# Output projections: who makes the low weights of the third and fourth ordinary tile, and when ScalarE rounds the fourth

### What does this kernel compute?

```python
def rmsnorm(x, g): ...
# each of the two layers:
h = rmsnorm(x, norm_g)
proj = jnp.einsum('btd,de->bte', h, w_in)            # input projection
...                                                  # layer 0: pooling mixer + mLSTM; layer 1: sparse attention
y = jnp.einsum('bte,ed->btd', mixed, w_out)          # output projection, 2048 x 2048
return x + y, ...
```

### What was edited?

In both output projections the low weights of tiles 2 and 3 are made by VectorE in one 128x2048 subtraction (`lead_lo`) and no longer by GpSimd in four of 128x512. VectorE makes those of tile 2 after its second token sum (in layer 0 after the state update as well), and those of tile 3 after it has emptied tile 1. ScalarE rounds first tile 3 and then the third token sum, both ahead of the square of tile 0; before, it was the square, the token sum, tile 3. The new subtractions count on the semaphore `t_lo`, so the waits of TensorE and of the loads of the first pair (SyncE) move to it. GpSimd's loops lose these tiles.

```diff
@@ project
             if part[0] == 0:
-                pe.wait_ge(S["w_split"], t.n + 1)
+                if far:
+                    pe.wait_ge(S["t_lo"], 6 * (t.n > O1_BASE) + (1, 4)[t.n % 2 == 0 if t.n < O1_BASE else t.n % 2])
+                else:
+                    pe.wait_ge(S["w_split"], t.n + 1)
@@ load_pair
                 for x in range(4):
-                    sp.wait_ge(S["w_split"], pair.n - 1 + x // 2)
+                    sp.wait_ge(S["t_lo"], 6 * pair.r + (1, 4)[x // 2])
                     load_block(sp, pair, x)
@@ quick_product
             if pair.i == 0 and x in (1, 2, 4, 6):
-                pe.wait_ge(S["t_lo"], 4 * pair.r + (None, 1, 2, None, 3, None, 4)[x])
+                pe.wait_ge(S["t_lo"], 6 * pair.r + (None, 2, 3, None, 5, None, 6)[x])
@@ new function
+        def lead_lo(dve, own, t):
+
+            dve.wait_ge(S["w_hi"], t.n + 1)
+            nc.vector.tensor_tensor(WL[:, t.w], WR[:, t.p], WH[:, t.w].bitcast(F32), ALU.subtract).then_inc(S["t_lo"], 1)
+            own.done("t_lo")
@@ out_dve
             token_sum(dve, own, r, 2)
             if late is not None:
                 late(range(NS))
+            lead_lo(dve, own, Tile(base, 2))
             if r == 0:
                 dve.wait_ge(S["c_out"], 64 * NS)
...
             token_lo(dve, own, r, 2)
             add_squares(0, 0)
             empty(0, 1)
+            lead_lo(dve, own, Tile(base, 3))
             token_lo(dve, own, r, 3)
             add_squares(0, 1)
@@ out_act
             split_hi(act, own, Tile(base, 2))
             token_hi(act, r, 1)
             token_hi(act, r, 2)
+            split_hi(act, own, Tile(base, 3))
+            token_hi(act, r, 3)
             square(0, 0)
             weigh(0, 0)
-            token_hi(act, r, 3)
-            split_hi(act, own, Tile(base, 3))
             square(0, 1)
@@ gpsimd
-            with pool.Fori(0, (O0_BASE + 1) // 2) as i:
+            with pool.Fori(0, (O0_BASE - 1) // 2) as i:
                 for j in range(2):
                     split_lo(pool, Tile(2, j, i, 2))
-            split_lo(pool, Tile(O0_BASE + 3, 0))
+            split_lo(pool, Tile(O0_BASE + 1, 0))
             pool.wait_ge(S["q_lo"], 7 * N_QUICK)
-            pool.sem_inc(S["w_split"], 2 * N_QUICK)
+            pool.sem_inc(S["w_split"], 2 * LEAD - 2 + 2 * N_QUICK)
             split_lo(pool, Tile(G1_BASE, 0), 48)
-            with pool.Fori(0, (O1_BASE + 4 - A_BASE) // 2) as i:
+            with pool.Fori(0, (O1_BASE + 2 - A_BASE) // 2) as i:
```

### Where does the old version spend its time?

The page is one execution under the profiler, slowest core; times in us unless marked ns, Lnnn a source line. Parts: engine busy times, 40 slices in busy tenths (PEclk is TensorE's granted clock), DMA queues, the critical chain, the costliest instruction groups (busy, mean ns, idle before and its releaser), DMA issues.

```text
span 2153.6 us, 43274 instructions
## 1 busy us (share of the span) xinstructions
PE 2106.3 (98%) x17683; PEld 2002.8 (93%) x17683; DVE 1111.1 (52%) x2032; ACT 771.5 (36%) x1091; POOL 653.4 (30%) x488
## 2 busy tenths in 40 slices
PE   8999999999999997999999999999999999998998
PEld 7999999989999897999998998999998998998998
DVE  6423225135251377986246532664346632668786
ACT  5212124132241353463234322442234422346454
POOL 2444533425334241004330243113330243214100
PEclk9999999999999998999999999999999999999999
DMA  7333555637556344456554345353544245342444
GB/s 256 95 93 94 178 150 124 186 99 198 154 121 186 98 116 113 125 152 202 144 133 112 100 114 142 98 143 89 145 125 125 82 120 159 96 126 55 118 129 134
DMA packets 455626, 281.43 MB, mean 131 GB/s; under 512 B 19608, under 2 KB 446168, under 8 KB 454131
## 3 DMA queue, kind: packets, MB, share of 16 engines
q1 hardware_dynamic: 455435, 278.73, 46.5%
HBM read 249.87 MB, written 45.99 MB: 137 GB/s over the span
## 4 chain that ended last, share of the span: by engine, by line
PE 47%; issue 35%; POOL 14%; DVE 3%; ACT 1%; DMA 0%; POOLq 0%; SPq 0%; DVEq 0%; ACTq 0%
PE ps L437 31%; POOL w_lo L413 14%; PE ps L651 11%; PE ps L1297 1%; PE ps L1241 1%; PE ps L1224 1%; PE ps L1306 1%; DVE h_lo L533 1%; DVE scratch L2130 1%; PE ps L1265 0%; ACT h_hi L486 0%; PE ps L1614 0%; DMA scratch<-in_state_mlstm_n 0%; DVE quick_ab L679 0%; DVE h_lo L494 0%
## 5 line engine op out<-in xcount | busy, mean ns | idle before, releaser
L413 POOL TENSOR_TENSOR w_lo<-w_raw,w_hi 128x512 fp32r<-128x512 f32 (+1 forms) x484 | 653.2, 1380 | 1346.4 <-ACT w_hi L397 1004.6
L437 PE MATMUL ps<-h_hi,w_hi 128*128 128x260 f32 x3872 | 811.5, 291 | 23.7 <-POOL w_lo L413 15.0
L437 PE MATMUL ps<-h_hi,w_lo 128*128 128x260 f32 x3872 | 782.3, 284 | 0.0
L437 PE MATMUL ps<-h_lo,w_hi 128*128 128x260 f32 x3872 | 781.0, 283 | 0.0
L437 PEld LDWEIGHTS ps<-h_hi,w_hi 128*128 128x128 f32 x3872 | 601.9, 189 | 48.6 <-issue 23.7
L437 PEld LDWEIGHTS ps<-h_hi,w_lo 128*128 128x128 f32 x3872 | 597.9, 189 | 0.1
L437 PEld LDWEIGHTS ps<-h_lo,w_hi 128*128 128x128 f32 x3872 | 597.1, 188 | 0.1
L397 ACT ACTIVATE w_hi<-w_raw 128x2048 fp32r<-128x2048 f32 x108 | 205.9, 1906 | 521.2 <-PE ps L437 503.7
L501 DVE TENSOR_TENSOR scratch<-ps,rstd 128x520 f32<-128x520 f32 x48 | 33.6, 699 | 266.1 <-PE ps L437 265.5
L1822 ACT ACTIVATE scratch<-ps,scratch 128x128 f32<-128x128 f32 (+3 forms) x128 | 66.3, 523 | 126.1 <-DVE scratch L2302 125.7
L651 PE MATMUL ps<-h_hi,w_hi 128*128 128x260 f32 x384 | 108.4, 282 | 0.4 <-DVE ps L627 0.4
(11 more groups left out here) (405 smaller groups left out, 2644.3 us busy)
## 6 DMA issues: line engine op xcount, KB each, us to landing
w_raw<-in_w_in SPq DMA_DIRECT2D x113, 1024.0 KB, 5.8
w_raw<-in_w_out SPq DMA_DIRECT2D x48, 512.0 KB, 5.2
scratch<-in_cache_kv_sel SPq DMA_DIRECT2D x256, 64.0 KB, 1.9
scratch<-in_cache_kv_win SPq DMA_DIRECT2D x128, 128.0 KB, 2.5
scratch<-in_cache_kv_cmp SPq DMA_DIRECT2D x256, 64.0 KB, 2.0
out_kvw_s<-in_cache_kv_win SPq DMA_DIRECT2D x24, 512.0 KB
x_scratch<-xy SPq DMA_DIRECT2D x2, 4160.0 KB, 14.2
x_res<-x_scratch SPq DMA_DIRECT2D x32, 260.0 KB, 2.8
```

The lines of the kernel that those rows point to most:

```text
L413: ins = nc.gpsimd.tensor_tensor(WL[:, t.w, k:k + 4, 0:n], WR[:, t.p, k:k + 4, 0:n], WH[:, t.w, k:k + 4, 0:n].bitcast(F32), ALU.subtract)
L437: mm = nc.tensor.matmul(PS[0:m, bank + c, 0:HALF], lhsT=w[:, t.w, k, 0:m], rhs=h[:, k, c * HALF:(c + 1) * HALF], start=(at == 0 and x == 0 ...
```

### What were the times without the change?

| | before |
|---|---|
| median of 3 runs | 2154.61 us (2153.84 to 2155.46) |
| profiled execution, its own time | 2156.15 us |
| its span in the profile | 2153.6 us |
| TensorE matmul busy | 2106.3 us (98%) |
| TensorE weight load busy | 2002.8 us (93%) |
| VectorE busy | 1111.1 us (52%) |
| ScalarE busy | 771.5 us (36%) |
| GpSimd busy | 653.4 us (30%) |
| mean granted clock of TensorE | 0.994 |

### What did the forecast say?

TensorE was taken to bound both output projections, except where it stands still for low weights. From 2154.6 us, 8.0 saved in layer 0 and 5.4 in layer 1 gave 2141.2; predicted 2141 us, range 2136 to 2147.

### What happened to the run time?

The kernel now needs 0.64% less time.

| | before | after |
|---|---|---|
| median | 2155.03 us (2153.84 to 2155.87, 4 runs) | 2141.06 us (2140.48 to 2141.77, 4 runs) |
| profiled execution, its own time | 2156.15 us | 2140.79 us |
| span in the profile | 2153.6 us | 2138.1 us |
| mean granted clock of TensorE | 0.994 | 0.999 |

The kernel became 14.0 us faster: ratio 0.9936, 95% interval 0.9918 to 0.9953. The two profiled spans lie 15.5 us apart; one execution of each is not as good a measure as the medians, so the traces are used for where the time went and the medians for how much.

The account below looks back on a forecast made before the run.

Parts of the forecast that it names:

- Cause and direction: Both output projections: TensorE's waits for low weights and slower clock cost 14.1 us (layer 0) and 5.4 (layer 1); faster 0.95.
- VectorE's queue in layer 0: Layer 0: sixteen state updates end near 805, tile 2's subtraction near 807.3, tile 3's near 821.5; new waits 1.2 and 2.7 us.
- The clock behind the new waits: Layer 0, after the new waits: about 2.2 us for the clock, so 6.1 of 14.1 us stay and 8.0 are saved.
- the forecast sum: Both output projections: 8.0 us saved in layer 0 and 5.4 in layer 1, taken from 2154.6 us.
- Layer 1: Layer 1: low weights come at 1981.2 (tile 2, wanted 1986.7) and near 1995 (tile 3, wanted 1998); 5.4 us saved.
- The first pair keeps up: First pair after the ordinary tiles: its loads start earlier as well, so its preparation should keep up; no size given.
- The way to the other side: First pair: four added subtractions (9.3 us) push its splits past TensorE's arrival, pauses lower the clock; about 2160 us, slower 0.02.

### Why was the prediction right, and where a term of it was off?

**Cause and direction: right.** The prediction took the whole gain from two waits of TensorE for low weights, 11.4 us for tile 3 in layer 0 and 3.6 us for tile 2 in layer 1, and from the slow clock behind them. Both waits are gone, and the stretches between and behind the two stages kept their lengths (1132.2 against 1131.8 us, 138.5 against 138.4). The kernel went from 2155.03 to 2141.06 us, ratio 0.9936 (0.9918 to 0.9953); 2141 was forecast.

**The main cause is that VectorE took the tiles over from GpSimd.** With VectorE's subtractions alone, ScalarE's rounding left in its old order, the kernel took 2140.73 us, the same as with both. With the early rounding alone, GpSimd still making all low weights, it took 2150.37 us, 5.6 us less than before. The early rounding adds nothing to the first because VectorE's own queue comes to tile 3 at 818.5 us, and ScalarE has rounded it by 816.7 even in the old order. The prediction had not separated the two parts.

**Why VectorE wins: two effects.** First, one 128x2048 subtraction takes 2.29 us on VectorE, while GpSimd took 5.0 us for such a tile at its quickest in the trace of the kernel before, 8.0 for tile 3 of layer 0, and 12.8 us beside long VectorE work in layer 1. The Trainium skill (GPSIMD Engine Reference, "3.1 Elementwise — side-by-side cycle accounting") gives 4497 ns against 2293 ns for a two-input fp32 operation of 2048 columns; the trace agrees for VectorE (2.29 us), and GpSimd is somewhat slower here (5.0 us, in four pieces of 512). No run had GpSimd subtract in one piece or VectorE in four, so what the form itself is worth stays open.

Second, GpSimd's work slows VectorE. The sixteen state updates took 8.3 us where GpSimd was idle, and 12.1 and 13.0 us where it made tile 2 beside them. In the kernel before, the first four of them took 5.8 us, until GpSimd was done with tile 2 at 802.3, and the other twelve 6.2. With tile 2 alone moved to VectorE, tile 3 left to GpSimd, the updates took 8.3 us again, and the kernel 2143.00 us. The Trainium skill (SBUF — State Buffer, "Who interferes with whom") says that a VectorE instruction with two SBUF inputs contends with a GpSimd instruction that reads SBUF. The update and the long subtractions have two such inputs, and they slowed, so the trace agrees. The emptying of a tile, which has one of its two inputs in PSUM, took 0.70 us beside GpSimd and without it.

**VectorE's queue in layer 0: right to within 0.6 us.** The prediction had the state update done at 805, tile 2's low weights at 807.3, tile 3's at 821.5, and new waits of 1.2 and 2.7 us. The trace has 804.6, 806.9, 820.9, and waits of 1.35 and 2.19 us. The step that needed most trust, that the update would shorten from 12 to about 8.2 us, came out at 8.30. The prediction let the token sums follow tile 2's subtraction at once. That held, but it rested on something that it did not name: before, VectorE had waited 2.26 us behind the update until the states were stored, and the subtraction of 2.29 us now fills just this gap. So the work added ahead of the third token sum cost VectorE no time.

**The clock behind the new waits: mis-sized.** The prediction let 2.2 us of slow clock stay in layer 0. After waits of 1.35 and 2.19 us TensorE ran on at a granted clock of 1.00. Tiles 1 to 3 took 38.6 us there, against 34.6 in layer 1, where they had no wait; less the 3.5 us of waits, at most 0.5 us were lost. So the stage saved 10.0 us from tile 0 to tile 3, not 8.0. A wait of 4.51 us, made by doing tile 3's subtraction twice, was followed by a mean granted clock of 0.83 and 2.2 us lost; the term would have been right for such a wait and not for two short ones. The stages and the spans fell by more than the forecast sum (15.3 and 15.5 us against 13.4), while the first medians lie 14.0 us apart and the kernel with VectorE's subtractions alone lay 15.2 us under the kernel before on its chip. That 2141 was met to 0.1 us is thus partly luck.

**Layer 1: right.** Forecast were 5.4 us, 3.6 of wait and 1.8 of slow clock; tile 0 to tile 3 took 39.9 us before and 34.6 after, 5.3 less. The low weights come 5.5 us ahead of TensorE for tile 2. The 1.8 us are not a fixed price: with the early rounding alone the same wait of 3.6 us was followed by some 2.7 us lost.

**The first pair keeps up: right, but this was closer than the prediction told.** It had said that the pair's loads start earlier and that the preparation should follow. They start at 819.0 in place of 824.0, and TensorE doesn't wait at the first pair. With the early rounding alone it did, for 3.0 and 2.0 us: there VectorE emptied tile 1 at 823.2 in place of 817.9, and the pair's loads, which come behind that, began at 824.3. The kernel before had the same late loads, hidden behind the long wait for tile 3. With tile 2 alone moved to VectorE the loads began at 821.8, and a wait of 1.6 us stayed. The first pair is thus the next limit behind the ordinary tiles, and it came in time as GpSimd no longer worked beside VectorE.

**The way to the other side: did not come.** The prediction's slower case was that 9.3 us of added VectorE work would push the pair's splits past TensorE. VectorE's busy time over the span fell instead, from 1111.1 to 1108.5 us, so its other instructions became 11.8 us shorter: the update by 3.8, the third and fourth token sum of layer 1 by 1.0 each, and most of the remainder is in the rests and the sums of squares.

### What carries over to other kernels?

Read a helper engine's cost in both ways: its own duration beside the busy neighbour, and what its work adds to the neighbour's instructions at the same time. Here moving 9.2 us of work onto VectorE lowered VectorE's busy time. When a wait of TensorE is taken away, look for the next consumer of the same queues: the early rounding alone took away 11.4 us of wait, gave back 5.0 at the first pair and about 3 more by a lower clock there. Look for gaps in the queue that takes the work: 2.29 us of new work went into a gap of 2.26. And count a TensorE pause by the trace: here those up to 2.19 us cost about their length, and those of 3.6 us and more some 2 to 3 us on top.

### What did the runs show of the hardware?

- GpSimd and VectorE slow each other. GpSimd took 5.0 us for a tile's low weights at its quickest, 5.6 us beside the state updates, 7.3 us with some of its time alone, and 12.6 to 12.8 us beside 128x2080 subtractions. VectorE's subtractions of that size took up to 3.3 us in place of 2.33, and a state update 1.46 us in place of 0.52.
- Some TensorE pauses cost no more than about their length. The granted clock stayed at 1.00 (2.4 GHz) after waits of 1.35, 1.64, 1.71 and 2.19 us. It fell after waits of 3.00, 3.6, 4.51 and 11.42 us, and the mean over tile 3 was 0.83 and 0.82 after the last two. The pause of 11.4 us, over twice as long, cost only little more clock than that of 4.5 us: 2.3 against 2.2 us beyond the 11.9 us of a tile 3 at full clock. The lower level shows as 0.50 (1.2 GHz) in the middle of the long pause.
- The price of a pause varies. The same wait of 3.6 us in layer 1 was followed by 1.8 us lost in the kernel before and some 2.7 us with the early rounding alone, and a pause of 3.1 us in layer 0 cost 1.2 us more in one kernel than in another that was alike up to there.
